# mLSTM chunk loop: transposes of a normalised chunk two chunks behind, with a fourth numerator buffer

## The diff under test

On TensorE the transposes of chunk c - 2 follow the attend matmuls of chunk c, in place of those of chunk c - 1. VectorE's pass over the transposed chunk and GpSimd's gate run three chunks behind in place of two. The rotation of the three banks has the same kinds in the same places, with the index of y lowered by one, and two y at the end. The numerators have four buffers in place of three; the small row buffer `rowt`, used only ahead of the loop, moves into the fourth.

```diff
@@ order of the bank uses
-        if c >= 1:
-            order += [("y", c - 1)]
-    order += [("y", NT - 1)]
+        if c >= 2:
+            order += [("y", c - 2)]
+    order += [("y", NT - 2), ("y", NT - 1)]
@@ buffers
-        rowt = sbuf(es, "rowt", [1, 4, 128], F32)
-        hsb = [sbuf(es, "hs%d" % i, [128, 4, 128], F32) for i in range(3)]
+        hsb = [sbuf(es, "hs%d" % i, [128, 4, 128], F32) for i in range(4)]
+        rowt = hsb[3][0:1, :, :]
@@ GpSimd (hsb[c % 3] is hsb[c % 4] here and everywhere)
-                if c >= 2:
-                    gate_out(c - 2)
+                if c >= 3:
+                    gate_out(c - 3)
                 scale(c)
-            gate_out(NT - 2)
-            gate_out(NT - 1)
+            for c in range(NT - 3, NT):
+                gate_out(c)
@@ TensorE
                 attend(c)
-                if c >= 1:
-                    back(c - 1)
+                if c >= 2:
+                    back(c - 2)
+            back(NT - 2)
             back(NT - 1)
@@ VectorE, outputs(c)
-                if c >= 3:
-                    dve.wait_ge(l_y, c - 2)
+                if c >= 4:
+                    dve.wait_ge(l_y, c - 3)
@@ VectorE, loop
                 state(c)
-                if c >= 2:
-                    back(c - 2)
+                if c >= 3:
+                    back(c - 3)
...
-            back(NT - 2)
-            back(NT - 1)
+            for c in range(NT - 3, NT):
+                back(c)
```

More of the change, by code:

```diff
@@ L338, in gate_out @@
                 pool.wait_ge(freed(("y", c)), nth(("y", c)))
-                pool.tensor_tensor(out=xmy[:, :, xcol(c * 128, 128)], in0=hsb[c % 3][:],
+                pool.tensor_tensor(out=xmy[:, :, xcol(c * 128, 128)], in0=hsb[c % 4][:],
                                    in1=zsb[(c // 4) % 2][:, :, tin(c)], op=ALU.mult).then_inc(l_y, 1)
@@ L439, in back @@
                 for h in range(4):
-                    t = pe.transpose(out=o[:, h * 128:(h + 1) * 128], in_=hsb[c % 3][:, h, :], identity=ident)
+                    t = pe.transpose(out=o[:, h * 128:(h + 1) * 128], in_=hsb[c % 4][:, h, :], identity=ident)
                 t.then_inc(m_rot, 1)
@@ L591, in norm @@
                 for h in range(4):
-                    act.activation(out=hsb[c % 3][:, h, :], in_=hsb[c % 3][:, h, :], func=AF.Identity,
+                    act.activation(out=hsb[c % 4][:, h, :], in_=hsb[c % 4][:, h, :], func=AF.Identity,
                                    scale=smb[c % 2][:, 56 + h:57 + h], bias=smb[c % 2][:, 60 + h:61 + h]).then_inc(l_ln, 1)
@@ L714, in outputs @@
                 abv = ABv
-                sm, hs = smb[c % 2], hsb[c % 3]
+                sm, hs = smb[c % 2], hsb[c % 4]
                 dve.wait_ge(l_ab, c + 1)
@@ L742, in back @@
                 for h in range(4):
-                    s = dve.scalar_tensor_tensor(out=hsb[c % 3][:, h, :], in0=bank(kind)[:, h * 128:(h + 1) * 128],
+                    s = dve.scalar_tensor_tensor(out=hsb[c % 4][:, h, :], in0=bank(kind)[:, h * 128:(h + 1) * 128],
                                                  scalar=part[:, MG + h:MG + h + 1], in1=xcv[:, h, tok(c)],
```

## The computation

```python
def step(carry, inp):                      # one chunk, 4 heads of 128
    C, n, m = carry
    qb, kb, vb, ib, bb = inp
    ...
    s_qk = jnp.einsum('bhtk,bhsk->bhts', qb, kb) * jnp.exp(d - m_t[..., None])
    num = (jnp.einsum('bhts,bhsv->bhtv', s_qk, vb)
           + inter[..., None] * jnp.einsum('bhvk,bhtk->bhtv', C, qb))
    den = jnp.sum(s_qk, axis=-1) + inter * jnp.einsum('bhk,bhtk->bht', n, qb)
    h = num / jnp.maximum(jnp.abs(den), jnp.exp(-m_t))[..., None]
    ...                                    # C_new, n_new: decayed, plus this chunk
h_t = jax.nn.sigmoid(o_m) * h_t
y_m = head_layernorm(h_t, mnorm_g[l])
y_m = (y_m + skip_m[l] * x_cv) * jax.nn.silu(z_m)
```

## Where the time went without the edit

| | |
|---|---|
| time, median of 3 runs | 1784.77 us (1784.08 to 1790.1) |
| profiled execution: time, span of its slowest core | 1787.73 us, 1786.2 us |
| spans of the cores in it | 1772.5 to 1786.2 us |
| busy share TensorE / VectorE / ScalarE / GpSimd | 78% / 48% / 55% / 11% |
| mean granted TensorE clock of the slowest core | 0.940 |
| mLSTM stage, chunk loop, in the trace | about 300 to 605 us |
| 400 to 500 us: busy TensorE / VectorE / ScalarE / GpSimd, clock | 59.28 / 58.33 / 44.20 / 33.74 us, 0.93 |
| TensorE idle ahead of the transposes (L440), for ScalarE's normalisation (L592) | 68.0 us |

### Profiler output for the unedited kernel

The page is one execution under the profiler, slowest core; times in us unless marked ns, Lnnn a source line. Parts: engine busy times, 40 slices in busy tenths (PEclk is TensorE's granted clock), DMA queues, the critical chain, the costliest instruction groups (busy, mean ns, idle before and its releaser), DMA issues. The chain is left out here.

```text
span 1786.2 us, 34623 instructions; the slowest of 8 cores (1772.5 to 1786.2 us)
## 1 busy us (share of the span) xinstructions
PE 1401.7 (78%) x11364; PEld 788.1 (44%) x11364; DVE 855.2 (48%) x2353; ACT 985.8 (55%) x1592; POOL 193.6 (11%) x259
## 2 busy tenths in 40 slices
PE   1348766655655599998999999998996799919998
PEld 1233333333333355555555555555554344404443
DVE  2447845555557354325433353335423477714554
ACT  4856644444444166775777677776686466612222
POOL 1000013333334300010001000000001000010000
PEclk9999888899998799999999999999998899959999
DMA  9740000000000500020001100000000211064664
GB/s 216 218 104 1 1 1 1 1 1 1 1 1 1 48 1 2 2 25 1 2 2 14 12 2 1 2 2 1 2 2 6 21 13 13 1 138 136 208 201 154
DMA packets 46844, 69.66 MB, mean 39 GB/s; under 512 B 30160, under 2 KB 30288, under 8 KB 46672
## 3 DMA queue, kind: packets, MB, share of 16 engines
q1 hardware_dynamic: 14544, 52.34, 9.4%
q0 software_dynamic: 32128, 15.10, 7.6%
HBM read 65.75 MB, written 16.78 MB: 46 GB/s over the span
## 5 line engine op out<-in xcount | busy, mean ns | idle before, releaser
L966 ACT ACTIVATE pt<-psw 128x1024 bf16<-128x1024 f32 (+1 forms) x576 | 510.5, 964 | 179.9 <-PE psw L904 176.2
L921 PE MATMUL psw<-V,pt 128*128 128x129 bf16 x4224 | 344.7, 223 | 12.6 <-DVE osb L1019 6.2
L921 PEld LDWEIGHTS psw<-V,pt 128*128 128x128 bf16 x4224 | 243.1, 98 | 137.5 <-issue 132.3
L904 PE MATMUL psw<-qd,kd 64*128 64x512 bf16 (+3 forms) x1152 | 215.2, 368 | 5.8 <-ACT pt L966 2.4
L882 PE MATMUL psw<-hT,wd 128*128 128x512 bf16 x768 | 183.1, 383 | 15.0 <-POOL V L857 11.5
L367 PE MATMUL psw<-hT,wm_bf 128*128 128x512 bf16 x512 | 138.2, 420 | 52.8 <-DVE hs L743 42.9
L1137 PE MATMUL psw<-hT,wc 128*128 128x512 bf16 x512 | 123.8, 387 | 12.5 <-DMA wc<-w_in 11.8
L860 POOL TENSOR_TENSOR dsm<-dsm,dmhalf 128x4 f32<-128x4 f32 x32 | 32.2, 1008 | 735.5 <-DVE dsm L1046 735.5
L882 PEld LDWEIGHTS psw<-hT,wd 128*128 128x128 bf16 x768 | 71.3, 98 | 88.4 <-issue 20.1
L367 PEld LDWEIGHTS psw<-hT,wm_bf 128*128 128x128 bf16 x512 | 50.3, 105 | 122.2 <-issue 83.2
L904 PEld LDWEIGHTS psw<-qd,kd 64*128 64x128 bf16 x1152 | 59.5, 93 | 97.5 <-issue 50.3
(11 more groups left out here) (192 smaller groups left out, 2140.9 us busy)
## 6 DMA issues: line engine op xcount, KB each, us to landing
xt<-x SPq DMA_DIRECT2D x32, 512.0 KB, 4.6
hT<-x SPq DMA_DIRECT2D x32, 512.0 KB, 5.4
out<-hT SPq DMA_DIRECT2D x32, 512.0 KB, 3.7
wd<-w_in POOLq DMA_DIRECT2D x16, 256.0 KB, 10.2
wm_bf<-w_in POOLq DMA_DIRECT2D x8, 384.0 KB, 39.4
hT<-w_out POOLq DMA_DIRECT2D x12, 256.0 KB, 20.6
wkv_bf<-w_kv POOLq DMA_DIRECT2D x8, 256.0 KB, 16.9
wc<-w_in POOLq DMA_DIRECT2D x8, 256.0 KB, 8.3
```

What stands on the lines that cost most here:

```text
L904: x = pe.matmul(pair(s)[:, m, f:512], lhsT=kdb[h % 2][r, kb * 128:(kb + 1) * 128], rhs=qdb[(8 * h + g) % NQ][r, f:512], start=True, stop=T ...
L921: x = pe.matmul(ps[4 + a // 3][:, (a % 3) * 129:(a % 3 + 1) * 129], lhsT=ptb[s % NP][:, m, t * 128:(t + 1) * 128], rhs=V1b[h % 2][:, kb, : ...
L966: act.activation(out=ptb[s % NP][:, :, f:512], in_=pair(s)[:, :, f:512], func=AF.Exp).then_inc(d_exp, 1)
```

## Forecast, written ahead of the run

No engine was taken as full; a dependency ring through VectorE and TensorE bounds the common chunks. 1784.8 - 15.9 (VectorE idle time) + 24 (lower clock) = 1793 us, range 1767 to 1812 us.

## Measured

Change in run time: +0.69%.

The changed kernel takes 1797.04 us (median) where the kernel before takes 1785.13 us: a ratio of 1.0069, with a 95% interval of 1.0046 to 1.0092. It is slower by about 12 us.

A forecast was written before the change was run, and what follows sets the result against it.

The forecast's parts named there:

- The wait of the transposes: TensorE idle in front of the transposes until ScalarE has normalised: 1.94 us in a common chunk, 68.0 us in all, removed.
- VectorE's idle time ahead of the state update: In the chunk loop, the only idle time expected to leave the path: 0.65 us in one chunk, about 15.9 us over the loop.
- the ring: Chunk-loop cycle: VectorE's state update and output pass, TensorE's z, o, k, v and attend, VectorE's numerator and statistics, state again.
- The two gaps of 1.94 and 2.27 us: TensorE's idle times in a common chunk, before the transposes and before z, expected to become one of 3.56 us.
- the merged gap: TensorE's single idle time of 3.56 us ahead of z in a common chunk, expected after the change.
- in 11 of 19 common chunks: Slower z and o at the lower clock, 2.2 us per chunk: 24 us back; if all lose it, 1811 us.
- both terms: Over the chunk loop: 15.9 us gained from VectorE's idle time, 24 us lost to TensorE's lower clock.
- The other side: TensorE's clock holds in the chunk loop, the whole 15.9 us stay gained, 1769 us; chance of faster 0.34.

## Afterwards

### Why the prediction was right

The main cause: once the transposes no longer wait, TensorE has one long gap per chunk, ahead of z (the first projection of a later chunk), in place of two short ones, and its granted clock falls from 1.00 to 0.50 behind that gap in 17 of the loop's 23 common chunks, those that don't end a block of four. The clock from 300 to 540 us is 0.79 in place of 0.92, the eight matmuls of z take 3.2 to 3.6 us in place of 1.89, and this costs more than the removed wait brings. With nothing but the wait put back, on data that it doesn't need, the changed kernel took 1781.79 us; with eight useless matmuls per common chunk in the gap it took 1761.62 us; as it is, it takes 1797.04 us.

Step by step, as the prediction had it:

- The wait of the transposes, 68.0 us in all, would go, but only VectorE's idle time ahead of the state update would leave the ring: 15.9 us. Right in kind: the first wait fell to 8.3 us and the second to 0.0. The term was too small: with the gap filled, so that the clock held, the changed kernel was 1.23% faster than before (ratio 0.9877, 0.9851 to 0.9902), some 22 us. Part of the rest is that the filled kernel also keeps the clock in the two common chunks that the kernel before lost it in (z of 2.71 and 3.57 us); the block of four with the first of them took 47.2 us, where the others took 44.3 to 44.6 us. The remainder was not taken apart.
- The two gaps of 1.94 and 2.27 us would merge into one of 3.56 us, as the bank of z still comes free after the state update. Right: the gap is 3.29 to 3.94 us in the trace, and TensorE waits 64.8 us over the loop for that bank in place of 42.9.
- The clock would fall behind the merged gap, as it did behind 3.34 us in every fourth chunk, at 2.2 us each, in 11 of 19 common chunks: 24 us. The mechanism was right, the count too low: 17 chunks lost it in the traced core, and no reason was given for 11 rather than for all. The filled kernel and the unfilled one lie 1.0069 - 0.9877 = 1.92 points of the time apart, 34 us, or 2.0 us for each of 17 chunks.
- So both terms were too small, the gain by 6 us and the loss by 10, and the two errors offset each other: 8 us of loss were forecast, 12 us measured. That the sum came so near is in part luck; with all 19 chunks counted, the same sum gave 1811 us.
- The other side, a clock that holds behind the merged gap and a time of 1769 us, did not come about by itself, but it describes what the kernel does once the gap is filled (1761.62 us).

That the length of the gap alone decides was the weak point of the argument, though it led to the right answer. With VectorE's pass over the transposed chunk moved ahead of the state update the gap was only 2.04 to 2.70 us, yet the clock fell in 14 of the 18 common chunks between the two ends of the loop, and the kernel took 1780.3 us (a single run) where 1725 to 1750 us were expected. The kernel before keeps the clock in 21 of its 23 common chunks, with more idle time per chunk in two pieces. What the clock needs beyond a short gap stays open here. The Trainium skill, in "TensorE: Matmul & The Clock Gate", section "Part 1: The HAM clock gate (the "warmup" mystery)", says that the lower clock is the default state and that activity releases it, with two levels of 1.2 and 2.4 GHz; the traces agree, with granted clocks of 0.50 and 1.00 and mixtures of the two only in stretches that a change falls into.

That the buffers are innocent is shown: four of them in the old order took 1784.33 us, a ratio of 1.0002 (0.9990 to 1.0014).

### What to carry to other kernels

Removing a wait on an engine that is not the bottleneck moves its idle time rather than removing it; ask where the idle pieces meet, and whether TensorE keeps its clock across what results. If the trace shows slow matmuls behind one gap already, a change that makes other gaps as long may pay the price that can be read from there, per gap; the length alone did not settle here whether it is paid. Here a few throwaway matmuls in the gap turned a loss of 0.7% into a gain of 1.2%, while the same matmuls in the kernel before cost 0.2%. Together with the one wait put back, which brought the clock and the time back with all else of the change in place, this tells the clock from the other causes tried.

### What the runs showed of the hardware

The clock can fall while TensorE is at work: behind a gap of 2.13 us it fell in the stretch in which the engine was busy for the whole microsecond (granted clock 0.56, then 0.50), after 1.00 throughout the gap.

VectorE's decay of the state reads two operands from SBUF, and what it takes depends on whether GpSimd's multiplication beside it started first. With VectorE's pass over the transposed chunk moved ahead of the state update, GpSimd started 0.13 us earlier, at 447.13 us, and took 1.04 us; the decay took 1.46 us, and 1.36 us as its mean over the loop, where the changed kernel has 0.70 us. In the kernel before the two overlap as well, but the decay mostly starts first; then it takes 0.70 us, and GpSimd's instruction up to 1.46 us:

```profile
526.44 0.70 DVE L704 TENSOR_TENSOR Cn<-Cn,Ebc 128x516 f32<-128x516 f32 x1
526.58 1.46 POOL L317 TENSOR_TENSOR xcv<-xcv,part 128x512 bf16<-128x512 bf16 x1
```

In one chunk of the kernel before GpSimd came 0.01 us earlier. There the decay took 1.58 us and the gap ahead of z grew to 3.15 us, and this is the chunk whose z took 2.71 us:

```profile
335.53 1.04 POOL L317 TENSOR_TENSOR xcv<-xcv,part 128x512 bf16<-128x512 bf16 x1
335.54 1.58 DVE L704 TENSOR_TENSOR Cn<-Cn,Ebc 128x516 f32<-128x516 f32 x1
...
338.30 2.71 PE L367 MATMUL psw<-hT,wm_bf 128*128 128x512 bf16 x8 [3.15 <-DVE hs L743]
```

The Trainium skill, in "SBUF — State Buffer", section "Terms", says that the two engines share a port pair that one of them holds for a whole instruction while the other waits. The traces agree, as 1.46 us is 0.70 us and most of the other engine's 1.04 us, and as it is the one that starts second that is longer.
